# A projection tile split around the second product of a block-inverse join, and inverse root means by square root and reciprocal, in a two-block sequence model kernel

**Profile.** How to read it: one execution, slowest core, us unless ns; L and a number is a source line. 1 busy time by engine, 2 the same in 40 slices (tenths; PEclk the granted TensorE clock), 3 DMA queues, 4 the chain that set the end, 5 groups by cost and what they waited for, 6 DMA issues and landing times. The chain is left out here.

```text
span 4123.6 us, 55232 instructions
## 1 busy us (share of the span) xinstructions
PE 3762.0 (91%) x22472; PEld 2394.1 (58%) x22472; DVE 2281.5 (55%) x3988; ACT 1321.4 (32%) x2225; POOL 268.2 (7%) x233
## 2 busy tenths in 40 slices
PE   7789998988989979898898988899999999899998
PEld 4477645774654457744765654477667676344443
DVE  3475357745663456356765654266666667533453
ACT  3342244424543234144423446211111111131003
POOL 0110000000000011010000000121111222000000
PEclk9898798978999989899998999999999999999999
DMA  4223212102033332311112022211111110312331
GB/s 159 92 80 96 68 40 74 52 24 95 13 106 106 111 104 79 103 31 58 52 59 97 13 93 75 67 36 36 38 39 41 36 36 11 127 56 62 94 116 51
DMA packets 300860, 281.17 MB, mean 68 GB/s; under 512 B 16945, under 2 KB 273073, under 8 KB 300609
## 3 DMA queue, kind: packets, MB, share of 16 engines
q1 hardware_dynamic: 300608, 277.65, 20.8%
HBM read 204.27 MB, written 73.33 MB: 67 GB/s over the span
## 5 line engine op out<-in xcount | busy, mean ns | idle before, releaser
L3291 DVE SCALAR_TENSOR_TENSOR cv<-glu,params,cv 128x1024 f32<-128x1024 f32 x240 | 338.5, 1410 | 6.1
L1451 PE MATMUL ps<-hT,w_cols 128*128 128x512 f32 x576 | 255.6, 603 | 13.6 <-PEq L158 13.6
L399 PE MATMUL ps<-hT,w_cols 128*128 128x512 f32 x448 | 204.0, 616 | 3.2 <-PEq L158 3.2
L1451 PEld LDWEIGHTS ps<-hT,w_cols 128*128 128x128 f32 x576 | 111.2, 194 | 153.0 <-issue 151.0
L3589 PE MATMUL ps<-hT,wr 128*128 128x512 f32 x360 | 161.7, 592 | 0.0
L399 PEld LDWEIGHTS ps<-hT,w_cols 128*128 128x128 f32 x448 | 87.8, 198 | 116.5 <-issue 116.5
L3113 PE MATMUL ps<-w_i,hT 128*128 128x128 f32 x1152 | 132.6, 275 | 0.0
L3113 PEld LDWEIGHTS ps<-w_i,hT 128*128 128x128 f32 x1152 | 130.6, 192 | 0.0
L3267 POOL TENSOR_TENSOR Sp<-Sp,Rp 128x520 f32<-128x520 f32 (+1 forms) x56 | 88.4, 1579 | 639.4 <-DVE W L3308 639.4
L3097 PE MATMUL ps<-hT,w_f 128*128 128x347 f32 x384 | 116.0, 462 | 6.9 <-DMA w_f<-in_w_in 6.9
L3104 PE MATMUL ps<-hT,w_q 128*128 128x512 f32 x256 | 111.9, 595 | 9.2 <-DVE attn L3316 9.2
(11 more groups left out here) (909 smaller groups left out, 7709.3 us busy)
## 6 DMA issues: line engine op xcount, KB each, us to landing
w_cols<-in_w_in SPq DMA_DIRECT2D x32, 512.0 KB, 3.9
wr<-in_w_in SPq DMA_DIRECT2D x24, 512.0 KB, 5.1
hT_hbm<-hT SPq DMA_DIRECT2D x2, 4096.0 KB, 14.6
hT<-hT_hbm SPq DMA_DIRECT2D x2, 4096.0 KB, 13.6
fh<-hT_hbm SPq DMA_DIRECT2D x16, 512.0 KB, 4.6
fh_again<-hT_hbm SPq DMA_DIRECT2D x16, 512.0 KB, 4.6
x<-in_x SPq DMA_DIRECT2D x8, 512.0 KB, 8.3
ahead<-kb_hbm SPq DMA_DIRECT2D x16, 256.0 KB, 3.4
```

The lines of the kernel that those rows point to most:

```text
L399: q = pe.matmul(ps[:, proj_bank(n, b), :], lhsT=wc[:, n % 3, k, :], rhs=hT[:, k, P + b * 512:P + (b + 1) * 512], start=(k == 0), stop=(k = ...
L1451: q = pe.matmul(ps[:, proj_bank(n, b), :], lhsT=wc[:, n % 3, k, :], rhs=hT[:, k, P + b * 512:P + (b + 1) * 512], start=(k == 0), stop=(k = ...
L3291: vec.scalar_tensor_tensor(out=cv[:, h % 2, :], in0=src, scalar=w, in1=cv[:, h % 2, :], op0=ALU.mult, op1=ALU.add).then_inc(*VEC(f"tap{h}_ ...
```

**Timings so far.**

| | us |
|---|---|
| median of 3 runs (lowest to highest) | 4106.85 (4068.61 to 4108.99) |
| the profiled execution's own time / span of its trace | 4125.37 / 4123.6 |
| TensorE matmul busy | 3762.0 (91%), mean granted clock 0.939 |
| VectorE busy / ScalarE busy | 2281.5 (55%) / 1321.4 (32%) |
| table loads for the Ln / for the Exp of the output stages' token norms | 24 of 1.283 each / 24 of 1.283 each |
| the same in the tail's last norms | 8 / 8 |
| ScalarE's Ln / Exp of one 128x1 column | 0.294 / 0.203 |
| VectorE's RECIPROCAL of a 128x1 column (in the attention) | 0.15 |
| TensorE idle before L2947 and L2955 in layer 0's output stage | 10.2 and 4.7 |
| one 128x384 filling tile of the gdn stage, eight matmuls | 5.16 (from one copy of it to the next) |
| one 128x256 filling tile of the rwkv stage | 3.45 to 3.5 |
| rwkv join: TensorE gaps inside the second round, batch 0 / batch 1 | 1.20 / 1.80 |
| gdn join, batch 1: second transpose pair of the inverses, its last start / first round of products starts | 833.2 / 834.09 |
| gdn join, batch 1: TensorE gaps inside the second round | 1.56 and 2.00 |

**Task.**

```python
def rms_norm(x, g):                      # as in rmsnorm of the second block
    y = x * lax.rsqrt(jnp.mean(x * x, axis=-1, keepdims=True) + EPS)
    return y * g
...
for layer in range(DEPTH):               # DEPTH = 2
    h = rms_norm(x, norm_g[layer])
    cols = split_columns(h @ w_in[layer])
    y_gdn = gdn_branch(...)              # chunked in the kernel; root mean over each head at its end
    y_mla = mla_branch(...)
    y_rwkv = rwkv7_branch(...)           # chunked; mean and root variance over each head at its end
    mix = concatenate([y_gdn, y_mla, y_rwkv]) * silu(cols['gate'])
    x = x + mix @ w_out[layer]
x = rms_norm(x, final_norm_g)
...
h_res = h_res + merged @ w_out[l]        # second block
return rmsnorm(h_res[:, N_META:], final_g)
```

**Patch.** In both recurrence stages the eighth filling tile of each batch is no longer computed ahead of the join. Its first four matmuls (k 0 to 3) stand between the join's two rounds of products, its last four behind the second round. In the rwkv stage it writes the bank WB, in the gdn stage its bank is unchanged; ScalarE copies it out behind the first `right_side`, and in the rwkv stage the first chunk of a batch waits for that copy before it writes WB.

In the output stages and the tail's last norms, ScalarE does Sqrt alone and VectorE follows with a reciprocal. The other places with Ln and Exp keep them.

```diff
@@ rwkv stage, TensorE
+def last_tile(b, k0, k1):
+    name, h, w = (("late", late_h[1], late_w), ("fill", fh[:, 1], fw))[b]
+    if k0 == 0:
+        pe.wait_ge(*DMA.upto("late_h1" if b == 0 else "fh1", NT // 2))
...
+    for k in range(k0, k1):
+        q = pe.matmul(ps[:, WB, 0:REST], lhsT=h[:, k, :], rhs=w[:, k, :], start=(k == 0), stop=(k == KD - 1))
+    if k1 == KD:
+        q.then_inc(*PE(f"{name}{NT - 1}"))
@@ first_half
+    if s % 4 == 0:
+        pe.wait_ge(*ACT[f"{'fill' if s else 'late'}{NT - 1}"])
@@ join(b)
     last.then_inc(*PE(f"pc{b}_{hf}"))
+    last_tile(b, 0, KD // 2)
     pe.wait_ge(*VEC[f"RY{b}"])
...
     last.then_inc(*PE(f"of{b}_{hf}"))
+    last_tile(b, KD // 2, KD)
@@ the batches
-for n in range(NT):
+for n in range(NT - 1):
     late_columns(n)
 join(0)
...
-for n in range(NT):
+for n in range(NT - 1):
     fill(n)
 join(1)
@@ rwkv stage, ScalarE
 right_side(s)
+if s == 0:
+    late_columns(NT - 1)
 first_half(s)
@@ gdn stage, TensorE
-def fill(n):
+def fill(n, k0=0, k1=KD):
...
@@ join(b)
+    fill(NT * b + NT - 1, 0, KD // 2)
     pe.wait_ge(*VEC[f"RY{b}"])
...
+    fill(NT * b + NT - 1, KD // 2, KD)
@@ output stages, ScalarE: scales(p)
-act.activation(g_rs[:, :], g_ss[:, :], FN.Ln, bias=cst("eps"), scale=1.0 / GD).then_inc(*ACT(f"ln_g{p}"))
+act.activation(g_rs[:, :], g_ss[:, :], FN.Sqrt, bias=cst("eps"), scale=1.0 / GD).then_inc(*ACT(f"g_root{p}"))
 act.wait_ge(*VEC[f"rss{p}"])
-act.activation(r_rs[:, :], r_ss[:, :], FN.Ln, bias=cst("rw_eps"), scale=1.0 / RD).then_inc(*ACT(f"ln_r{p}"))
-act.wait_ge(*ACT[f"ln_g{p}"])
-act.activation(g_rs[:, :], g_rs[:, :], FN.Exp, scale=-0.5).then_inc(*ACT(f"g_rs{p}"))
-act.wait_ge(*ACT[f"ln_r{p}"])
-act.activation(r_rs[:, :], r_rs[:, :], FN.Exp, scale=-0.5).then_inc(*ACT(f"rs{p}"))
+act.activation(r_rs[:, :], r_ss[:, :], FN.Sqrt, bias=cst("rw_eps"), scale=1.0 / RD).then_inc(*ACT(f"r_root{p}"))
@@ inverse_norm(r, t); meta_norm and the tail's norm likewise
-act.activation(x_rs[:, r, t:t + 1], x_ss[:, r, t:t + 1], FN.Ln, bias=cst("eps"), scale=1.0 / DM).then_inc(*ACT(f"ln{r}_{t}"))
-act.wait_ge(*ACT[f"ln{r}_{t}"])
-act.activation(x_rs[:, r, t:t + 1], x_rs[:, r, t:t + 1], FN.Exp, scale=-0.5).then_inc(*ACT(f"rs{r}_{t}"))
+act.activation(x_rs[:, r, t:t + 1], x_ss[:, r, t:t + 1], FN.Sqrt, bias=cst("eps"), scale=1.0 / DM).then_inc(*ACT(f"root{r}_{t}"))
@@ output stages, VectorE: normed(t); final, mixed and the tail's final likewise
-vec.wait_ge(*ACT[f"rs{r}_{t}"])
+vec.wait_ge(*ACT[f"root{r}_{t}"])
+vec.reciprocal(x_rs[:, r, t:t + 1], x_rs[:, r, t:t + 1]).then_inc(*VEC(f"rs{r}_{t}"))
+vec.wait_ge(*VEC[f"rs{r}_{t}"])
```

More of the change, by code:

```diff
@@ L809, in build @@
                         TURNS += [f"p{s}_0", f"p{s}_1", f"p{s}_2", f"p{s}_3", f"kt{s}"]
-                    TURNS += [f"late{n}" for n in range(NT)] + ["pc0_0", "pc0_1", "of0_0", "of0_1"]
+                    TURNS += [f"late{n}" for n in range(NT - 1)] + ["pc0_0", "pc0_1", "of0_0", "of0_1"]
                     for s in range(4):
                         TURNS += [f"p{s + 4}_0", f"p{s + 4}_1", f"p{s + 4}_2", f"o{s}", f"p{s + 4}_3", f"kt{s + 4}"]
-                    TURNS += [f"fill{n}" for n in range(NT)] + ["pc1_0", "pc1_1", "of1_0", "of1_1"] + [f"o{s}" for s in range(4, NT)]
+                    TURNS += [f"fill{n}" for n in range(NT - 1)] + ["pc1_0", "pc1_1", "of1_0", "of1_1"] + [f"o{s}" for s in range(4, NT)]
                     def pair_of_banks(name):
@@ L868, in fill @@
                                 q.then_inc(*PE(f"fill{n}"))
+                            def last_tile(b, k0, k1):
+                                name, h, w = (("late", late_h[1], late_w), ("fill", fh[:, 1], fw))[b]
+                                if k0 == 0:
+                                    pe.wait_ge(*DMA.upto("late_h1" if b == 0 else "fh1", NT // 2))
+                                    if b:
+                                        pe.wait_ge(*ACT["w2_3"])
+                                        pe.wait_ge(*VEC["w2_3"])
+                                for k in range(k0, k1):
+                                    q = pe.matmul(ps[:, WB, 0:REST], lhsT=h[:, k, :], rhs=w[:, k, :], start=(k == 0), stop=(k == KD - 1))
+                                if k1 == KD:
+                                    q.then_inc(*PE(f"{name}{NT - 1}"))
                             def late_columns(n):
@@ L1089, in late_columns @@
                                     act.wait_ge(*DMA.upto(f"fo{n % 2}", n // 2))
-                                act.copy(fo[:, n % 2, :], ps[:, pair_of_banks(f"late{n}"), 0:TM_LATE]).then_inc(*ACT(f"late{n}"))
+                                act.copy(fo[:, n % 2, :], ps[:, pair_of_banks(f"late{n}") if n < NT - 1 else WB, 0:TM_LATE]).then_inc(*ACT(f"late{n}"))
                             def filled(n):
@@ L1094, in filled @@
                                 act.wait_ge(*DMA.upto(f"fo{n % 2}", NT // 2 + n // 2))
-                                act.copy(fo[:, n % 2, :], ps[:, pair_of_banks(f"fill{n}"), 0:REST]).then_inc(*ACT(f"fill{n}"))
+                                act.copy(fo[:, n % 2, :], ps[:, pair_of_banks(f"fill{n}") if n < NT - 1 else WB, 0:REST]).then_inc(*ACT(f"fill{n}"))
                             def right_side(s):
@@ L1165, in _ @@
                                 right_side(s)
+                                if s == 4:
+                                    filled(NT - 1)
                                 first_half(s)
@@ L1674, in claim @@
                                 return pair_of_banks(name)
-                            def fill(n):
[L1677 to L1685, removed]
+                            def fill(n, k0=0, k1=KD):
+                                if k0 == 0:
+                                    pe.wait_ge(*DMA.upto("fw", n // NT + 1))
+                                    pe.wait_ge(*DMA.upto(f"fh{n % 2}", n // 2 + 1))
+                                    if n == NT:
+                                        pe.wait_ge(*ACT["w2_3"])
+                                        pe.wait_ge(*VEC["w2_3"])
+                                        pe.wait_ge(*VEC["S3"])
+                                    if n >= 2:
+                                        pe.wait_ge(*ACT[f"fill{n - 2}"])
+                                for k in range(k0, k1):
                                     q = pe.matmul(ps[:, WB + n % 2, 0:FILL], lhsT=fh[:, n % 2, k, :], rhs=fw[:, k, :], start=(k == 0), stop=(k == KD - 1))
-                                q.then_inc(*PE(f"fill{n}"))
+                                if k1 == KD:
+                                    q.then_inc(*PE(f"fill{n}"))
                             def diff(s, e):
@@ L1861, in _ @@
                                 pairs(s + 4, 1, 3)
-                            for n in range(NT, 2 * NT):
+                            for n in range(NT, 2 * NT - 1):
                                 fill(n)
@@ L1980, in _ @@
                                 right_side(s)
+                                if s == 4:
+                                    filled(2 * NT - 1)
                                 if s < NT - 1:
@@ L2802, in meta_norm @@
                             act.wait_ge(*ACT["sum_m"])
-                            act.activation(m_rs[:, :], m_ss[:, :], FN.Ln, bias=cst("eps"), scale=1.0 / DM).then_inc(*ACT("ln_m"))
-                            act.wait_ge(*ACT["ln_m"])
-                            act.activation(m_rs[:, :], m_rs[:, :], FN.Exp, scale=-0.5).then_inc(*ACT("rs_m"))
+                            act.activation(m_rs[:, :], m_ss[:, :], FN.Sqrt, bias=cst("eps"), scale=1.0 / DM).then_inc(*ACT("root_m"))
                         turned(0)
@@ L2855, in mixed @@
                             vec.tensor_tensor(r_in[:, 2, :, :], r_in[:, 2, :, :], rep(par("ln_b"), 2), ALU.add).then_inc(*VEC(f"r3{p}"))
-                            vec.wait_ge(*ACT[f"g_rs{p}"])
+                            vec.wait_ge(*ACT[f"g_root{p}"])
+                            vec.reciprocal(g_rs[:, :], g_rs[:, :]).then_inc(*VEC(f"g_rs{p}"))
+                            vec.wait_ge(*VEC[f"g_rs{p}"])
                             vec.tensor_tensor(h64(s), h64(s), col(g_rs[:, :], GD), ALU.mult).then_inc(*VEC(f"g1{p}"))
-                            vec.wait_ge(*ACT[f"rs{p}"])
+                            vec.wait_ge(*ACT[f"r_root{p}"])
+                            vec.reciprocal(r_rs[:, :], r_rs[:, :]).then_inc(*VEC(f"r_rs{p}"))
+                            vec.wait_ge(*VEC[f"r_rs{p}"])
                             vec.tensor_tensor(h64(y), h64(y), col(r_rs[:, :], RD), ALU.mult).then_inc(*VEC(f"r1{p}"))
@@ L2887, in final @@
                                 vec.wait_ge(*DMA["final_g"])
-                            vec.wait_ge(*ACT[f"rs0_{t}"])
+                            vec.wait_ge(*ACT[f"root0_{t}"])
+                            vec.reciprocal(x_rs[:, 0, t:t + 1], x_rs[:, 0, t:t + 1]).then_inc(*VEC(f"rs0_{t}"))
+                            vec.wait_ge(*VEC[f"rs0_{t}"])
```

(12 more changed lines are left out.)

**Effect.** New time over old: 0.9872, so faster.

| | before | after |
|---|---|---|
| median, us | 4107.92 (4068.61 to 4111.27, 4 runs) | 4050.80 (4039.45 to 4052.60, 4 runs) |
| ratio | | 0.9872 (95% interval 0.9829 to 0.9915) |
| profiled execution / span of its trace | 4125.37 / 4123.6 | 4039.45 / 4037.7 |
| mean granted TensorE clock of it | 0.939 | 0.961 |

The change makes the kernel 57 us faster, 1.3%. In a second measurement the ratio was 0.9861 (0.9823 to 0.9899). All ratios go by fast executions alone (two slow ones of 19 of the kernel before are left out beside the first four experiments, which makes its median there 4113.14), but the profiled execution of before was a slow one, and that of after a short one for its kernel, so the two traces differ by 86 us where the medians differ by 57.

What follows compares the result with a forecast made beforehand. TensorE, busy 91% of the span, was taken as the bound, so only closing its gaps or shortening its last chain pays. Norms 22 plus joins 8 make 30 us: 4107 to 4077, stated as 4075 us, range 4040 to 4093.

Steps and rivals of the forecast that it cites:

- The forecast for the rwkv joins: Rwkv joins: second-round gaps of 1.2 to 1.8 us can go, counted as 1.5 us for each join.
- The wait in the gdn joins: Gdn joins: TensorE arrives early and waits 2 us, in batch 1 about 3; gain counted 0.5 us each.
- The norms: Output stages and tail: Sqrt plus reciprocal saves about 2.5 us per norm on the path, together 22 us.
- The premise: Token norms: if Square and copies need no other table, Sqrt stays loaded and only the gates' Silu displaces it.
- The first layer's output stage: First layer's output stage: one norm per tile on the path, 6 us gained.
- the tail: End of the kernel: two norms, the second's start held up by the first, 3 us gained.
- The last layer's: Last layer's output stage: last-product chain 5, late gate load 5, first mix and meta row 2.5; sum 13 us.
- its longest wait behind the last product: Last layer's output stage: TensorE idles 9.5 us while two norms follow each other; 5 us gained.
- the late gate: Last layer's output stage: 9.6 us wait before a transpose, from a gate load after two norms of tile 1; 5 us gained.
- the gated branches: Last layer's output stage: the first mix and meta row, 2.5 us gained.
- The sum: Whole kernel: norms 22 us plus eight joins 8 us make 30 us, 0.7%.
- Within 1%: Whole kernel: time within 1% of before, chance 0.64; faster by over 1% had 0.32, slower by over 1% 0.04.

Runs made afterwards that it cites:

- the first four experiments: Rwkv split alone, gdn split alone, norms alone (each on the kernel before), and the whole change with the rwkv tile whole behind: ratios 0.9883, 1.0002, 0.9907, 0.9874.

**Why the prediction was right in its range and short in its sum.**

- **The main cause of the 57 us is TensorE's clock behind the rwkv joins, for which the forecast had no term: 25 to 35 us of them.** In the kernel before, the 32x32 products of a join and the gap among them were followed by a fall of the granted clock from 1.0 to 0.5. The recurrence that comes next, itself made of small products with waits, then ran at the low clock, in the longest case for some 70 us (from 379 to about 450 us). With full-width matmuls of the last tile between and behind the two rounds, the clock stayed at 1.00 (0.54 before, over the 60 us from the second join of layer 0). The rwkv split alone made the kernel 48 us faster (ratio 0.9883, 0.9822 to 0.9943). The two rwkv stages took 518 to 522 us in three traces with the split and 547 to 574 in three without, 38 us between the means; TensorE was busy 33 us less with the same products, which is the clock. Without the long profiled execution of the kernel before these differences are 30 and 25 us. And the kernel before with the same tile merely computed again behind each rwkv join, 19.3 us of useless products, was faster than without (0.996, 0.9926 to 0.9994).
- **The forecast for the rwkv joins, 1.5 us each, was the step that was mis-sized.** It counted the gaps in the second round of products, and these did close: from 5.6 us over the four joins (3.0 and 2.6 in the two layers) to 0.3. That is 5 of the 30 to 38 us; the rest is the clock. The rows that showed it were there before: the first product group of the recurrence behind the second join took 1.98 us, where the same sixteen products took 1.11 us in a later chunk of the first batch (and behind the second join of the changed kernel), and the page's row of clock digits had one of its two lowest values, 7, from 412 to 515 us. A term read from gaps alone can't see that. The two groups, both in the kernel before (start, us, engine, line):

```profile
287.34 1.11 PE L891 MATMUL ps<-Zc_w,KR_w 64*128 64x64 f32 x16
...
380.06 1.98 PE L891 MATMUL ps<-Zc_w,KR_w 64*128 64x64 f32 x16
```

- **The wait in the gdn joins was forecast, but the gain counted there did not come.** The prediction said that with a 5.16 us tile gone from ahead of the join, TensorE would be there 2 to 3 us before the inverses, and still counted 0.5 us a join, 2 us in all. The wait is 3.2 us a join, 12.8 in all, against 12.1 us of gaps closed; the gdn split alone measured 1.0002 (0.9965 to 1.0039). Nor do the traces show a gain: the two gdn stages, from their first product to the first of the attention, took 749 to 758 us in four with the split and 742 to 770 in four without. The clock still falls behind these joins: the granted clock of the 16 us of the second one was 0.69 before, and 0.83 in 15 us after. The added wait stands right at the start of the small products; that it is what keeps the clock from holding was not tried.
- **The norms: 22 us forecast, 26 in the traces.** The premise, that Sqrt stays loaded beside Square and the copies, held: 3 loads instead of 48 in the output stages' token norms, 1 instead of 16 in the tail. The first layer's output stage is 5.7 us shorter (forecast 6) and the second block with its tail 3.1 (forecast 3 for the tail). The last layer's, from its first w_out product to the next stage's first, is 17.1 shorter (168.7 to 151.6; forecast 13). Of this, 13 are idle time of TensorE, as forecast: its longest wait behind the last product fell from 9.5 to 4.4 us, the one that goes back to the late gate from 9.6 to 5.3, and those for the gated branches from 6.7 to 3.8 in all (forecast 5, 5 and 2.5). The other 4 are matmul time (132.9 to 129.0 us), with the granted clock of the stage up from 0.89 to 0.94, and no term stood for them. The norms alone measured 38 us with an interval of 23 to 54.
- **The sum.** For the rwkv stages 30 us (38 with the long trace of before), 26 for the norms and nothing for gdn make 56 to 64 by traces, against 57 by the medians. The ratios of the rwkv split alone and the norms alone would add up to 86 us; their intervals (23 to 73 and 23 to 54) are wide enough for the smaller sum, and what of the surplus is more than chance stays open. The time lay in the forecast range (4040 to 4093), on its fast side. That is in part luck and the width of the range: the 30 us of its sum rested on the norms and on gaps, and nothing in it stood for the clock. "Within 1%" had been given the larger chance, and the measured 1.3% is beyond it.

Two places of the Trainium skill bear on this. "TensorE: Matmul & The Clock Gate", in Part 1, says that a hardware block sets the array's clock, at one of two levels, by how busy the array has lately been. By that rule filler work can pay for itself, and the run with the redundant tile agrees: 19.3 us of added products, 16 us less time. "ScalarE: Activation LUTs", under "Table sets", says that ln followed by exp takes one load, since one set has both. The trace of the kernel before differs: every Ln and every Exp of the token norms had a load of its own, 1.283 us each, and most of what the norms gain comes from dropping those loads. The measurement decides.

What stays open is what in the join makes the clock fall, the 32x32 products themselves or the gap of 0.8 to 1.8 us among them: in nearly every join without full-width work in between they come together. With the tile whole behind the second round, a gap of 1.59 us in one join was not followed by a fall; with the tile computed again, one join had no gap and no fall, while the gdn split alone had a gap of 0.83 us in an rwkv join and a fall behind it.

**What to carry to other kernels.**

Before a gap or a group is priced, look at the granted clock in the 20 to 60 us behind it: a stretch of small products whose mean time is nearly twice that of the same products elsewhere can be worth more than all gaps in it, and moving full-width matmuls that have to be done anyway next to the small ones can buy it back. When a tile is taken from ahead of a wait to fill a gap behind it, subtract the slack that it covered; in gdn the two were equal. Where a kernel takes roots on ScalarE between squares and copies, count the table loads on the chain from the trace, and prefer the function whose table the neighbours share, with the reciprocal on VectorE (0.16 us).

**What the runs showed of the hardware that was not expected.**

- A kernel can get faster by doing more: four redundant tiles (19.3 us of matmul time) and 16 us less in all, by the ratio 0.996 (0.9926 to 0.9994).
- The time at the low clock behind one and the same join differed between kernels that agree there: from 379 to about 450 us in the trace of before, to about 405 with the norms alone, and to 384 with the gdn split alone (granted 0.54, 0.77 and 0.94 over the 60 us).
- A table load cost its 1.283 us and no further delay beside it: an Ln, a load and an Exp took 0.29 + 1.28 + 0.20 us back to back.
